# Where the head outputs turned through HBM are rounded and split, in a two-stack fp32 kernel

**Trace summary.** One profiled execution on the slowest core, in us unless ns is written; L12 is line 12 of the kernel. 1 busy time (PEld: TensorE's weight loads), 2 busy tenths in 40 slices (PEclk: granted clock), 3 DMA queues, 4 the chain that ended last, 5 costly groups with the idle time before them and its releaser, 6 DMA issues.

```text
span 3237.5 us, 46176 instructions
## 1 busy us (share of the span) xinstructions
PE 3196.2 (99%) x16730; PEld 2744.4 (85%) x16730; DVE 2033.6 (63%) x2331; ACT 1665.9 (51%) x2326; POOL 502.5 (16%) x425
## 2 busy tenths in 40 slices
PE   9999999999999999999999999999999999999999
PEld 7888887777888888888887878888889999999997
DVE  6666655555544456666654555444458888688975
ACT  5455455455444444454455555444446557465663
POOL 4544500000000003545500000000001000100000
PEclk9999999999999999999999999999999999999999
DMA  7665565656565555555666656555664544544454
GB/s 246 188 188 187 182 210 191 209 180 202 195 195 194 192 194 188 186 185 182 193 209 195 208 179 209 183 192 192 194 212 158 163 144 144 183 159 161 149 179 148
DMA packets 191862, 602.68 MB, mean 186 GB/s; under 512 B 21392, under 2 KB 48160, under 8 KB 191328
## 3 DMA queue, kind: packets, MB, share of 16 engines
q1 hardware_dynamic: 190240, 591.56, 57.0%
q0 software_dynamic: 1488, 9.26, 0.8%
HBM read 581.87 MB, written 18.87 MB: 186 GB/s over the span
## 4 chain that ended last, share of the span: by engine, by line
PE 95%; DMA 2%; ACT 1%; DVE 1%; SPq 1%; issue 0%; ACTq 0%; DVEq 0%
PE acc L2047 22%; PE acc L2049 22%; PE acc L2048 22%; PE acc L2416 5%; PE acc L2417 5%; PE acc L2418 5%; DMA UT<-u_moved 2%; PE acc L2343 1%; PE acc L2341 1%; PE acc L2342 1%; PE work L2117 1%; PE work L2479 1%; ACT QT L819 1%; DVE w_lo L1258 1%; SPq L498 1%; PE work L2387 1%
## 5 line engine op out<-in xcount | busy, mean ns | idle before, releaser
L1258 DVE TENSOR_TENSOR w_lo<-raw,w_hi 128x1024 fp32r<-128x1024 f32 x1055 | 1392.3, 1326 | 1118.8 <-ACT w_hi L731 985.2
L731 ACT ACTIVATE w_hi<-raw 128x1024 fp32r<-128x1024 f32 x831 | 871.7, 1056 | 931.2 <-PE acc L2049 927.0
L2047 PE MATMUL acc<-w_hi,hT_hi 128*128 128x512 f32 x2560 | 1012.9, 396 | 1.5 <-DVE hT_lo L1264 1.5
L2048 PE MATMUL acc<-w_lo,hT_hi 128*128 128x512 f32 x2560 | 999.1, 390 | 0.0
L2049 PE MATMUL acc<-w_hi,hT_lo 128*128 128x512 f32 x2560 | 999.0, 390 | 0.0
L2049 PEld LDWEIGHTS acc<-w_hi,hT_lo 128*128 128x128 f32 x2560 | 482.2, 188 | 102.2
L2047 PEld LDWEIGHTS acc<-w_hi,hT_hi 128*128 128x128 f32 x2560 | 483.3, 189 | 98.6 <-issue 1.7
L2048 PEld LDWEIGHTS acc<-w_lo,hT_hi 128*128 128x128 f32 x2560 | 483.3, 189 | 97.2
L745 ACT ACTIVATE w_hi<-raw 128x1024 fp32r<-128x1024 f32 x224 | 236.1, 1056 | 259.9 <-PE acc L2418 200.0
L2416 PE MATMUL acc<-h_hi,w_hi 128*128 128x272 f32 (+1 forms) x1088 | 318.5, 293 | 0.0
L2417 PE MATMUL acc<-h_lo,w_hi 128*128 128x272 f32 (+1 forms) x1088 | 311.8, 287 | 0.0
(11 more groups left out here) (379 smaller groups left out, 3771.0 us busy)
## 6 DMA issues: line engine op xcount, KB each, us to landing
raw<-weights SPq DMA_DIRECT2D x1056, 512.0 KB, 3.9
u_moved<-UB SPq DMA_DIRECT2D x32, 256.0 KB, 3.1
UT<-u_moved SPq DMA_DIRECT2D x128, 64.0 KB, 4.0
qk_moved<-QB SPq DMA_DIRECT2D x16, 512.0 KB, 4.4
QL<-qk_moved SPq DMA_DIRECT2D x64, 128.0 KB, 4.1
mat<-mats POOLq DMA_DIRECT2D x2, 1536.0 KB, 8.6
X<-x_in SPq DMA_DIRECT2D x8, 256.0 KB, 6.9
GB_rows<-rows POOLq DMA_DIRECT2D x1, 2048.0 KB, 9.9
```

The lines of the kernel that those rows point to most:

```text
L731: act.activation(w_hi[:, slot, :], raw[:, slot, :], ACT.Copy).then_inc(hi_ready, 1)
L1258: dve.tensor_tensor(w_lo[:, s % RING, :], raw[:, s % RING, :], w_hi[:, s % RING, :], ALU.subtract)\
L2047: pe.matmul(o, stat[0][:, kc, token], hi, start=(kc == 0), stop=False)
L2048: pe.matmul(o, stat[0][:, kc, token], lo, start=False, stop=False)
```

**Starting point.**

| what | value |
|---|---|
| time, median of 3 | 3231.87 us (3227.61 to 3239.13) |
| profiled execution, its own time | 3239.34 us |
| profiled execution, span | 3237.5 us |
| TensorE busy | 3196.2 us (99%) |
| VectorE busy | 2033.6 us (63%) |
| ScalarE busy | 1665.9 us (51%) |
| chain that ended last | PE 95%, DMA 2%, ACT 1%, DVE 1%, SPq 1% |
| weights pieces (`raw<-weights`) | 1056 of 512 KB, 3.9 us to landing |
| turned outputs (`UT<-u_moved`) | 128 of 64 KB, 4.0 us to landing |

**Computes.**

```python
def hybrid_layer(x, ...):
    h = rms_norm(x, norm_gain)
    (da_q, da_k, da_v, da_z, sb_q, sb_k, sb_v, sb_z, gate_a, gate_b) = split_columns(h @ w_in)
    ...
    oa = differential_attention(q1, q2, k1, k2, va, lam)      # softmax(q1 k1) - lam * softmax(q2 k2), times v
    ua = rms_norm(oa, subln_gain) * (1.0 - lambda_init) * silu(da_z)
    # stick breaking, with z = q k^T:
    #   log_fail = where(strict, log_sigmoid(-z), 0); after = reverse_cumsum(log_fail) - log_fail
    #   w = where(strict, exp(log_sigmoid(z) + after), 0)
    ub = stick_breaking_attention(qs, ks, vs) * silu(sb_z)
    y = sigmoid(gate_a) * (ua @ w_branch_a) + sigmoid(gate_b) * (ub @ w_branch_b)
    return x + y @ w_out
```

**Modification.** In a step, `u_hi(done)` moves on ScalarE from behind the fifth half's rounding (ahead of the softmax in a DA step, ahead of the copies of `QT` and the softplus in an SB step) to behind the ninth. `u_lo(done)` moves on VectorE from behind the seventh half's split to behind `stick_args` or `copy_aT`. Two waits are added for the shared memories: the softplus waits until the earlier `UB` is stored, and `make_u` until the earlier `UT` is split. No work is added or dropped.

```diff
--- before.py
+++ after.py
@@ -833,6 +833,7 @@
 
                 k = m["k"]
                 act.wait_ge(scored, m["n"] + 1)
+                act.wait_ge(u_stored, 16 * m["n"])
                 act.activation(SM[:, :, :], work[:, 2:4, 0:384], ACT.Abs).then_inc(sp_steps, 1)
                 act.wait_ge(sp_steps, 2 * k + 1)
                 act.activation(SM[:, :, :], SM[:, :, :], ACT.Exp, scale=-1.0).then_inc(sp_steps, 1)
@@ -867,8 +868,6 @@
                 split(u, 4, 5)
                 if prev["kind"] == "DA":
                     copy_qkT(prev)
-                if done:
-                    u_hi(done)
                 if prev["kind"] == "DA":
                     split(u, 5, 7)
                     softmax(prev)
@@ -879,8 +878,11 @@
                     softplus(prev)
                     split(u, 7, 8)
                     softplus_hi(prev)
-                late = prev and prev["kind"] == "SB"
-                split(u, 8, 11)
+                late = prev["kind"] == "SB"
+                split(u, 8, 9)
+                if done:
+                    u_hi(done)
+                split(u, 9, 11)
                 if late:
                     stick_weights(prev)
                 split(u, 11, 12)
@@ -1362,6 +1364,7 @@
 
             def make_u(m):
                 dve.wait_ge(z_ready, m["n"] + 1)
+                dve.wait_ge(uT_lo, m["n"])
                 if m["kind"] == "DA":
                     dve.wait_ge(o_rs, m["k"] + 1)
                     for t in range(NT):
@@ -1397,18 +1400,16 @@
                 split(u, 0, 6)
                 if not late:
                     mask_scores(prev)
-                split(u, 6, 7)
-                if done:
-                    u_lo(done)
-                split(u, 7, 8)
+                split(u, 6, 8)
                 if prev:
                     (softplus if late else mix_maps)(prev)
                 if late:
                     split(u, 8, 9)
                     softplus_lo(prev)
                 split(u, 8 + late, 10 + late)
-                if prev:
-                    (stick_args if late else copy_aT)(prev)
+                (stick_args if late else copy_aT)(prev)
+                if done:
+                    u_lo(done)
                 split(u, 10 + late, 12)
                 if this:
                     (qk_sums if this["kind"] == "DA" else turn_qk)(this)
```

**Forecast.** TensorE was taken to bound the kernel. Removing 33.5 us of idle time and 14 us of clock loss, 47.5 us together, from 3231.9 us gave near 3185 us, with a range of 3170 to 3204 us.

**Effect.** Faster: a run takes 1.4% less time than it did.

The changed kernel takes 3187.2 us (median of 4, 3187.02 to 3187.27) against 3230.07 us (median of 4, 3227.61 to 3239.13) for the kernel before: a ratio of 0.9862, 95% interval 0.9842 to 0.9882, so 1.4% faster. The profiled execution took 3187.27 us, with a span of 3185.4 us.

What follows compares the result with a forecast made beforehand.

Steps and rivals of the forecast that it cites:

- The cause: In SB steps TensorE's scores wait 33.5 us in 16 waits, as ScalarE awaits UT's landing before copying QT.
- The first term: TensorE's idle time waiting for QT in the SB steps: 33.5 us, all expected back.
- The second term: Lower TensorE clock after idle stretches in SB steps: about 15.7 us lost over 785 us, 14 us expected back.
- The start of the sum: The kernel before at 3231.9 us, from which the expected gain of 47.5 us was taken.
- the softplus chain: Before the SB steps' cumulation: 2.3 us spare, full clock eats well under 2; if caught, about 3232 us.
- The rests: u_lo on VectorE, 0.7 us, falls behind the stick arguments, where VectorE waits anyway.
- the two added waits: The waits that the change adds for shared memories were said to be long met; no size given.
- the DA steps: These steps show no TensorE wait for ScalarE's QT copies; the move there should buy nothing.

**Why the prediction was right, and where its parts were off.**

**The cause.** It was said that TensorE's scores wait because ScalarE first sits out the landing of UT (4.53 us in the step shown) and only then copies QT, which needs nothing from UT. This is the main cause of the outcome: the waits of 33.5 us are gone, and with them the clock that they cost. Two unlike edits that take this away brought nearly all of it or all: with the QT copies put ahead of the rounding and nothing else changed the kernel took 3190.2 us, and with UT loaded three halves earlier and no order changed on ScalarE 3186.7 us, beside 3187.2 us for the change and 3234.8 us for the kernel before in the same comparison as the two edits. With UT loaded one half later it took 3310.4 us. Moving only the rests on VectorE gave 3235.1 us, nothing. It was also said that the QT copies would be done some 3 us before TensorE needs them; they are done 3.0 us before.

**The first term, the idle time.** The prediction took 33.5 us of waits and expected all of it back. TensorE's time without work fell by 33.7 us.

**The second term, the clock.** The prediction said that each idle stretch is followed by a few microseconds at the lower level, read a loss of 15.7 us from a granted clock of 0.98 over 785 us, and expected 14 us of it back. The sum was near, but not each gap lowers the clock. In the trace of the kernel before 9 of the 16 gaps did and 7 did not. Here are four starts of the scores in that kernel (start us, us, instruction, [idle before]), then windows behind the gaps of 2.75 and 2.01 us and in the steps around them (us, busy by engine, PEclk, DMA share, GB/s):

```profile
497.01 0.70 PE L2117 MATMUL work<-QT 128*128 128x256 f32 x2 [1.52 <-ACT QT L819]
547.46 0.70 PE L2117 MATMUL work<-QT 128*128 128x256 f32 x2 [2.75 <-ACT QT L819]
597.14 0.75 PE L2117 MATMUL work<-QT 128*128 128x256 f32 x2 [2.01 <-ACT QT L819]
648.72 1.11 PE L2117 MATMUL work<-QT 128*128 128x256 f32 x2 [2.27 <-ACT QT L819]
```

```profile
498.00:547.00 49.00, 46.70 (x216) 38.75 (x214) 27.02 (x25) 25.88 (x30) 1.91 (x2) 1.00 0.64 204
547.00:551.00 4.00, 3.54 (x18) 3.06 (x19) 2.61 (x3) 3.95 (x6) 0.00 (x0) 1.00 0.09 12
597.00:601.00 4.00, 3.86 (x12) 3.33 (x13) 2.93 (x3) 3.32 (x5) 0.00 (x0) 0.58 0.14 24
602.00:648.00 46.00, 44.44 (x205) 36.83 (x203) 24.12 (x22) 22.56 (x26) 1.91 (x2) 1.00 0.66 208
```

The same step of the changed kernel takes 47.42 us from scores to scores:

```profile
538.81 0.59 PE L2118 MATMUL work<-QT 128*128 128x256 f32 x2
586.23 0.59 PE L2118 MATMUL work<-QT 128*128 128x256 f32 x2
```

From 497.01 to 547.46 us the clock stays at full, and the step takes 50.45 us: 47.42, the gap of 2.75 at its end, and 0.28 more. From 597.14 to 648.72 it takes 51.58 us: 47.42, the gap of 2.27, and 1.89 more, of which the same 0.28 leaves 1.6 for the clock. By these two steps 9 falls of the clock cost an estimated 14.4 us, and 16 gaps another 4.5 us beyond their shown length; 33.5 + 14.4 + 4.5 = 52.4, and the span fell by 52.1 us. So the 14 us for the clock were about right, although for a reason that holds in 9 steps of 16, and none of the loss stayed, where 1.7 us of it had been left standing: the clock over the SB steps is 1.00. The term that the prediction put at nothing is the third, what a gap costs beyond its shown length at full clock. The 18.4 us by which TensorE's busy time fell are the second and the third together. A part of the third is an artefact of the counting: matmuls start 0.23 us apart and last 0.39 us each by the trace, so an estimated 0.16 us of overlap is lost before a gap begins to count.

The Trainium skill, "TensorE: Matmul & The Clock Gate", section "What's actually happening", says that a gate in front of the array passes all clock pulses or half of them, by how busy the engine has lately been. The traces agree: with UT loaded one half later the granted clock was 0.50 for 4 us behind a gap of 4.74 us, and in the changed kernel it was 1.00 in the SB steps once the gaps were gone.

**The start of the sum.** The prediction took its rows from an execution of 3239.3 us and subtracted them from the median of 3231.9 us, 7.4 us lower. From the execution that the rows belong to, its 47.5 us give 3191.8 us, 4.5 us above the 3187.3 us of the profiled execution after; from the median they gave 3185, 2 us below the outcome. So the closeness of the forecast is in part luck, two errors that worked against each other. By the traces the gain is 52.1 us, by the medians of the first comparison 42.9 us, by those of the second 47.6 us (3234.8 - 3187.2).

**The spread.** The kernel before spread over 3223.9 to 3245.6 us, and the changed one over 0.25 us. Two traces of the old order on ScalarE show where it comes from: one waited 28.4 us for QT, with 5 of the 16 gaps lowering the clock, and spanned 3225.6 us; the other waited 33.5 us, with 9 such gaps, and spanned 3237.5 us. The 5.1 us of waits and four falls of the clock at 1.6 us come to 11.5 us, of a difference of 11.9. Of the 13 executions of the second comparison the shortest had a mean granted clock of 0.998 and the longest of 0.994. That the changing landing time of UT (2.8 to 5.7 us) sets the waits is in keeping with this, but it wasn't tried by itself.

**What a wait costs.** Each profiled execution against the changed kernel's span of 3185.4 us:

| kernel | TensorE waits in the attention, us | gaps in front of the scores that lowered the clock | span, us | above 3185.4 | per us waited |
|---|---|---|---|---|---|
| changed kernel | 0 | none | 3185.4 | 0 | |
| before, rests moved only | 28.4 | 5 of 16 | 3225.6 | 40.2 | 1.42 |
| before | 33.5 | 9 of 16 | 3237.5 | 52.1 | 1.56 |
| before, UT loaded later | 74.1 + 5.5 | 16 of 16 | 3307.3 | 121.9 | 1.53 |

**What could have taken it back.** The prediction named the softplus chain: 2.3 us spare between `sm_lo` and the cumulation's first matmul, of which full clock would eat well under 2. In the changed kernel `sm_lo` ends at 599.69 us and that matmul starts at 601.18, so 1.5 us stayed. The danger was real, though small. With the QT copies put first but the rounding left in its old place, 5 of 16 steps waited for that chain, 2.0 us in all, and the kernel was 3.0 us slower than with the full change. Moving the rounding behind the ninth half keeps this away, and so does loading UT earlier, which gave 3186.7 us.

**The rests, the two added waits and the DA steps.** They were expected to cost and to gain nothing. The rest's 0.68 us on VectorE stand in front of 1.26 us of idling, ScalarE and VectorE wait on neither added semaphore in the trace of the changed kernel, and the DA steps had full clock and no gap already before (380.0 us of TensorE work in the 380 us from 60 to 440, PEclk 1.00).

**What to carry to other kernels.**

Where the bounding engine waits for a short copy on another engine, look at what that engine waited for before the copy: an operation ahead of it in program order may sit on a DMA that the copy doesn't need. Either put the copy first or issue the DMA earlier; here the first gave 1.4% and the second 1.5%, and both also narrowed the spread from over 20 us to under 3. Price short gaps of TensorE at more than their length, as a sum over many: in this kernel a microsecond waited cost 1.4 to 1.6 on average, though a single gap may cost no clock at all. Take the start of a sum and its rows from the same execution where executions differ by 20 us.

**What the runs showed of the hardware.**

TensorE gaps of 2 to 3 us, one in some 50 us of otherwise dense work, can bring the granted clock down behind them, but need not. In the kernel before, the gap of 2.01 us was followed by 4 us at 0.58, and the longer one of 2.75 us by 4 us at 1.00. Over that trace and the one with only the rests moved, none of the 10 gaps of 0.7 to 1.6 us lowered the clock, and 14 of the 22 gaps of 2.0 to 2.8 us did. With UT loaded one half later all 16 gaps of 4.3 to 4.7 us did. What decides between two gaps of like length isn't shown.

A fall behind a gap of 2 to 3 us cost 1.6 us in the step worked out above. With the longer gaps a step took 54.65 us from scores to scores, at 561.23 and 615.88 us:

```profile
561.23 1.22 PE L2117 MATMUL work<-QT 128*128 128x256 f32 x2 [4.68 <-ACT QT L819]
615.88 1.22 PE L2117 MATMUL work<-QT 128*128 128x256 f32 x2 [4.74 <-ACT QT L819]
```

That is 47.42, the gap of 4.74, and 2.49 more, so 2.2 us for the clock by the same working. The 42.0 us by which the busy time then lay above that of the changed kernel, where it had been 18.4 us, come from both: more of the gaps lower the clock, and each fall costs more.

The four loads of UT took 3.0 us to land (median) when they were issued a half later, and 3.9 to 4.0 us in the other kernels. Why wasn't looked into.
